# The order of steps in the input projection of a hybrid RWKV-7 and forgetting-attention decoder

## The diff under test

Only the list changes; the work on each engine is the same. The scaling by `a` (`la_mul`) and the clamp (`kss_max`) of a key tile move from behind the next wide tile to between its second and third quarter. The four narrow query tiles stand in a row, with the logs and exponentials of the key sums behind them. `key_norm` 0 and 1 move behind the first value tile, `key_norm` 2 and 3 into the second. The four FoX sums, two of which stood behind one value tile and two behind the next, are spread over the value tiles, and the scalings and the query step move later. A wide tile's place for VectorE and for the plan of the ring is its last quarter.

```diff
--- before.py
+++ after.py
@@ -757,19 +757,21 @@
     out += wide(K0 + 2) + [("tanh", None), ("key_mix", 1)]
     out += wide(K0 + 3) + [("lw", 0), ("la", 0), ("key_mix", 2)]
     out += wide(FK0) + [("lw", 1), ("la", 1), ("kss", 0), ("key_mix", 3), ("lw_scan", 0)]
+    each = lambda kind, *ns: [(kind, n) for n in ns]
     for f in range(3):
         later = [("lw", f + 2), ("la", f + 2)] if f + 2 < FT else []
-        out += wide(FK0 + 1 + f) + later + [("kss", f + 1), ("la_mul", f), ("kss_max", f), ("lw_scan", f + 1)]
-    each = lambda kind, *ns: [(kind, n) for n in ns]
-    out += wide(FF0) + [("la_mul", 3), ("kss_max", 3), ("fox_square", 0)]
-    out += nar(FQ0, FQ0 + 1) + each("kss_log", *range(FT)) + each("kss_exp", *range(FT)) + each("key_norm", 0, 1)
-    out += nar(FQ0 + 2, FQ0 + 3) + [("query_square", None), ("forget", 0)]
-    out += wide(FV0) + [("forget_exp", None), ("forget_log", None), ("fss", 0), ("fox_square", 1), ("fss", 1), ("fox_square", 2)]
-    out += each("fss_exp", 0, 1) + each("key_norm", 2, 3)
-    out += wide(FV0 + 1) + [("fss", 2), ("fox_square", 3), ("qss", None), ("fss", 3)] + each("fss_exp", 2, 3) + [("qss_exp", None)]
-    out += each("fss_mul", 0, 1) + [("forget", 1)]
-    out += wide(FV0 + 2) + each("fss_mul", 2, 3) + [("query", None), ("mids", None)]
-    out += wide(FV0 + 3) + [("past", None), ("mids_exp", None)]
+        w = wide(FK0 + 1 + f)
+        out += w[:2] + [("la_mul", f), ("kss_max", f)] + w[2:] + later + [("kss", f + 1), ("lw_scan", f + 1)]
+    w = wide(FF0)
+    out += w[:2] + [("la_mul", 3), ("kss_max", 3)] + w[2:] + [("fox_square", 0)]
+    out += nar(*range(FQ0, FQ0 + FT)) + [("query_square", None), ("forget", 0)]
+    out += each("kss_log", *range(FT)) + each("kss_exp", *range(FT))
+    out += wide(FV0) + [("forget_exp", None), ("forget_log", None)] + each("key_norm", 0, 1) + [("fss", 0), ("fox_square", 1)]
+    w = wide(FV0 + 1)
+    out += w[:2] + [("fss", 1), ("fox_square", 2)] + each("fss_exp", 0, 1) + each("key_norm", 2, 3) + w[2:]
+    out += [("fss", 2), ("fox_square", 3), ("qss", None)]
+    out += wide(FV0 + 2) + [("fss", 3)] + each("fss_exp", 2, 3) + [("qss_exp", None)] + each("fss_mul", 0, 1) + [("forget", 1)]
+    out += wide(FV0 + 3) + each("fss_mul", 2, 3) + [("query", None), ("mids", None), ("past", None), ("mids_exp", None)]
     out += nar(*range(R0, R0 + FT)) + nar(LG0) + [("own_mix", None)]
     out += wide(V0) + [("lg_sigmoid", None), ("v_mix", 0), ("rkp", None)]
     out += wide(V0 + 1) + [("g2", None), ("v_mix", 1)]
```

## The computation

```python
x = x + 0.5 * swiglu_ffn(x, ffn1_norm, ffn1_wg, ffn1_wu, ffn1_wd)
h = rms_norm(x, mix_norm)
p = h @ w_in                       # RWKV columns | FoX q, k, v, forget | two gates
p_a, q, k, v, f_logit, g_a, g_b = jnp.split(p, [c1, c2, c3, c4, c5, c6], axis=-1)
# RWKV branch: token shift, then per key head
kk = k * k_k
kk = kk / jnp.maximum(jnp.sqrt(jnp.sum(kk * kk, axis=-1, keepdims=True)), 1e-12)
k = k * (1.0 + (a - 1.0) * k_a)
# FoX branch
q = rms_norm(q, fox_q_norm)
k = rms_norm(k, fox_k_norm)
logf = jax.nn.log_sigmoid(f_logit + fox_b_f)
...
merged = jax.nn.sigmoid(g_a) * (y_a @ w_o_a) + jax.nn.sigmoid(g_b) * (y_b @ w_o_b)
x = x + merged @ w_out
x = x + 0.5 * swiglu_ffn(x, ffn2_norm, ffn2_wg, ffn2_wu, ffn2_wd)
```

## The kernel as it stood

| what | value |
|---|---|
| median of 3 runs | 944.35 us (941.62 to 944.81) |
| the profiled execution | 941.73 us, span of its slowest core 939.9 us |
| spans of the cores | 897.8 to 939.9 us, mean granted clock 0.935 to 0.907 |
| PE busy | 839.3 us (89% of the span) |
| DVE busy | 530.5 us (56%) |
| ACT busy | 257.6 us (27%) |
| POOL busy | 51.1 us (5%) |

### Its profile

One profiled execution on the slowest core, in us unless ns is written; L12 is line 12 of the kernel. 1 busy time (PEld: TensorE's weight loads), 2 busy tenths in 40 slices (PEclk: granted clock), 3 DMA queues, 4 the chain that ended last, 5 costly groups with the idle time before them and its releaser, 6 DMA issues. The chain is left out here.

```text
span 939.9 us, 15178 instructions; the slowest of 8 cores (897.8 to 939.9 us)
## 1 busy us (share of the span) xinstructions
PE 839.3 (89%) x6494; PEld 727.6 (77%) x6494; DVE 530.5 (56%) x820; ACT 257.6 (27%) x390; POOL 51.1 (5%) x58
## 2 busy tenths in 40 slices
PE   3999999999999999978886996889669987779998
PEld 3999999999999999978885895769425654446664
DVE  5555544555445555737555484531694324868986
ACT  4311100111001112212115412543432102547784
POOL 0000000000000000080000002000050031000000
PEclk9999999999999999998997997855577788789999
DMA  8233252222322222331114122000083245969992
GB/s 266 73 94 98 82 182 90 91 85 79 107 93 89 92 85 94 102 119 56 61 30 137 37 81 63 1 1 1 22 313 94 77 154 169 380 206 307 333 370 100
DMA packets 34795, 115.39 MB, mean 123 GB/s; under 512 B 5912, under 2 KB 6680, under 8 KB 34728
## 3 DMA queue, kind: packets, MB, share of 16 engines
q1 hardware_dynamic: 31512, 104.95, 33.8%
q0 software_dynamic: 3072, 9.44, 3.2%
q10 hardware_dynamic: 144, 0.04, 0.0%
HBM read 113.54 MB, written 0.87 MB: 122 GB/s over the span
## 5 line engine op out<-in xcount | busy, mean ns | idle before, releaser
L242 PE MATMUL ring<-f_nh,wide_hi_f 128*128 128x260 f32 x992 | 288.2, 291 | 27.2 <-DVE wide_lo_f L230 23.0
L244 PE MATMUL ring<-f_nh,wide_lo_f 128*128 128x260 f32 x992 | 285.5, 288 | 2.3 <-issue 2.3
L243 PE MATMUL ring<-f_nl,wide_hi_f 128*128 128x260 f32 x992 | 285.0, 287 | 2.7 <-issue 2.7
L242 PEld LDWEIGHTS ring<-f_nh,wide_hi_f 128*128 128x128 f32 x992 | 192.5, 194 | 28.7 <-issue 20.0
L244 PEld LDWEIGHTS ring<-f_nh,wide_lo_f 128*128 128x128 f32 x992 | 192.3, 194 | 3.6 <-issue 3.6
L243 PEld LDWEIGHTS ring<-f_nl,wide_hi_f 128*128 128x128 f32 x992 | 192.5, 194 | 2.3 <-issue 2.0
L230 DVE TENSOR_TENSOR wide_lo_f<-wide_raw,wide_hi_f 128x1024 fp32r<-128x1024 f32 (+1 forms) x86 | 103.2, 1200 | 3.0
L242 PE MATMUL ring<-f_hh,wide_hi_f 128*128 128x260 f32 x352 | 99.5, 283 | 0.0
L244 PE MATMUL ring<-f_hh,wide_lo_f 128*128 128x260 f32 x352 | 99.4, 282 | 0.0
L243 PE MATMUL ring<-f_hl,wide_hi_f 128*128 128x260 f32 x352 | 99.3, 282 | 0.0
L228 DVE CAST wide_hi_f<-wide_raw 128x1024 fp32r<-128x1024 f32 (+1 forms) x86 | 58.0, 674 | 24.3 <-DMA wide_raw<-in_up 8.6
(11 more groups left out here) (358 smaller groups left out, 1171.7 us busy)
## 6 DMA issues: line engine op xcount, KB each, us to landing
wide_raw<-in_up SPq DMA_DIRECT2D x44, 512.0 KB, 3.7
stream_raw<-in_up SPq DMA_DIRECT2D x34, 512.0 KB, 8.0
wide_raw<-in_w_in SPq DMA_DIRECT2D x27, 512.0 KB, 3.5
stream_raw_early<-in_w_gate SPq DMA_DIRECT2D x16, 512.0 KB
wide_raw<-in_down SPq DMA_DIRECT2D x16, 448.0 KB, 3.3
stream_raw_early<-in_down SPq DMA_DIRECT2D x11, 512.0 KB, 5.9
stream_raw<-in_down SPq DMA_DIRECT2D x11, 512.0 KB, 10.0
stream_raw_early<-in_up SPq DMA_DIRECT2D x10, 512.0 KB, 10.0
```

Of the source, the lines that this page charges most:

```text
L242: self.nc.tensor.matmul(out, wh, hi[:, k, c], start=k == 0, stop=False)
L243: self.nc.tensor.matmul(out, wh, lo[:, k, c], start=False, stop=False)
L244: return self.nc.tensor.matmul(out, wl, hi[:, k, c], start=False, stop=k == kn - 1)
```

## Forecast, written ahead of the run

TensorE's order of work was taken as the bound: 16.9 us of waits removed, plus 5.0 us of clock returned, less 5.0 us for new waits and half clock, gave 16.9 us off 944.35: 927 us, range 919 to 938.

## On the chip

Run time went down by 4.0%.

The changed kernel took 906.94 us (median of 4 executions, lowest 902.38), the kernel before beside it 944.58 us: ratio 0.960, 95% interval 0.950 to 0.970. The profiled execution took 909.29 us; its slowest core, core 2, spanned 907.5 us.

The account below looks back on a forecast made before the run.

Parts of the forecast that it names:

- The clamp: Projection: clamping key sums ahead of the wide tile's own evacuation frees its slot in time, removing two TensorE waits, 5.9 us.
- The split of the first value tile: Projection: narrow tiles no longer behind key norms, so VectorE splits the first value tile before TensorE asks, removing 7.4 us.
- The FoX sums: Projection: sums set apart remove two waits, 3.6 us; the second sum newly waits about 2.4 us for its square.
- The late split of the RWKV value tile: Projection, VectorE: two key scalings, the query and the 4.42 us scan make the next split about 1.1 us late.
- The clock: Projection: of 8.1 us lost to granted clock, 5 us counted back; 1.5 us at half clock behind new waits.
- shift whole: After the projection: all later stages follow its end and shift unchanged, so 944.35 - 16.9 gives 927.4 us.
- The expected worst case: Later stages: shifted, they meet a lower granted clock and give back more than the gain, ending near 948 us; slower 0.06.

## Looking back

### Why the prediction was wrong in size

**Main cause of the outcome.** The new order takes 20 us out of the projection in the mean over the cores (18 to 23 us, core by core). The order used to let TensorE stand three times: for a clamp of the key sums that VectorE did late, for the split weights of the first value tile, which VectorE made behind key norms, and between sums of the FoX keys that share one buffer for squares. TensorE's waits there fell from 16.9 to 2.7 us on the slowest cores, and the clock, 0.95, 0.78 and 0.94 in three stretches between the second FoX key tile and the last FoX value tile, became 1.00, which gave 6.0 us more; the three stretches fell by 7.9, 9.9 and 3.3 us, and the one behind them grew by 0.9. The mean span over the eight cores fell by 23.0, 19.8 and 18.7 us on three occasions. The fall measured, from 944.6 to 906.9 us, holds 17 us more than that. They do not come from the order of steps as far as the runs show: on the two later occasions the same two kernels were 21.2 and 15.5 us apart.

**The forecast.** 927 us was forecast, 16.9 us below 944.35, with a range of 919 to 938; 906.9 us was measured. The direction and the mechanism held, the time lay outside the range.

**The clamp.** The prediction put 5.9 us on the two key sums that waited for a ring slot until VectorE had clamped the sum before. Right: with the clamp alone moved into the next wide tile, that wait was gone and the stretch from the second FoX key tile to the forget tile fell from 31.3 to 23.4 us. The 2.0 us beyond the wait are clock (0.95 to 1.00).

**The split of the first value tile.** It put 7.4 us on the key norms that stood ahead of it on VectorE. Right as a wait: it vanished with the four narrow query tiles in a row, as the only edit too. But that edit alone took only 5 us off the mean core, since ScalarE's roots then delay the FoX sums, whose waits grew from 3.6 to 7.1 us.

**The FoX sums.** It counted 3.6 us of waits gone, and a new one of 2.4 us. The new one measured 2.0 us. What it missed is that the spread also avoids the longer wait that the row of narrow tiles would make: with clamp and narrow tiles moved and the sums left in pairs those waits were 7.1 us (4.9 and 2.2) and the projection 129.8 us, against 122.5 us with them spread.

**The late split of the RWKV value tile.** Forecast at 1.1 us, for the scan of 4.42 us ahead of it; measured 0.7 us.

**The clock.** This term of the sum was mis-sized. 5 us were counted back and 1.5 us lost again behind the new waits, 3.5 net; 6.0 us came back. On the core measured, the new waits of 2.0 and 0.7 us left the clock at 1.00; four of the eight cores lost 1.6 us in the stretch of the value tiles (25.2 against 23.6 us), so the 1.5 us were right for those. With new waits of 2.7 us where 3.5 were counted, this is the whole difference between the 16.9 us forecast and the 20.2 us that the projection lost. The kernel before shows the fall and rise: after the 7.4 us wait the clock was 0.50 from 504 to 508 us and 1.00 from 512 to 521 us. The Trainium skill, "TensorE: Matmul & The Clock Gate", section "What's actually happening", says that the throttled clock is the default and activity lifts it; by that rule removed waits return clock as well, and the trace agrees, 0.78 to 1.00 where the 7.4 us wait went.

**The step that failed.** It is the step from the projection to the time: the prediction let all later stages "shift whole" and took 16.9 us from 944.35, one occasion's slowest core. They do shift whole in the mean: mixing took 196.0 us before and 196.5 us after, the last stage 150.7 and 150.6 us. But the time is that of the slowest of eight cores, and mixing takes 184 to 212 us on different cores of one execution, for the same work, longer where TensorE is granted less clock (0.80 to 0.71). Ahead of the projection one die is late besides: its cores came to the second key tile at 424 to 435 us in all eight traces, those of the other die at 416 to 418. The maximum thus lies above the mean by an amount that differs from execution to execution: in the mean 24 (one execution), 20 and 18 us on the three occasions for the kernel before, 11, 19 and 19 us for the change. On the first occasion the kernel before drew a large one and the change a small one; of the 32.4 us between the slowest cores of the two traces 21.8 lie in the projection, 6.3 ahead of it and 4.0 in mixing. So most of the 20 us by which the time came out below the forecast is luck as far as the runs show, and no merit of the change: the forecast's own terms, waits and clock, were short by only 3.3 us. The forecast started from one occasion's slowest core and allowed 8 us downwards; the two later medians of the change, 917.2 and 922.1 us, lie on either side of the range's lower bound of 919.

**What stays open.** Why the change's first executions (902 to 909 us) all lay below nearly all later ones (904 to 925), and the four of the kernel before beside them (942 to 951) in the upper part of theirs or above it (mostly 927 to 945), isn't settled. The two later occasions were on different chips; chance and a difference of chips are both possible. What sets which core gets the lower clock in mixing, and which die comes late to the projection, was not tried either. The expected worst case, that later stages meet a lower clock and give the gain back, did not occur in the mean.

### What to carry to other kernels

When all cores do the same work and the time is the slowest core's, forecast the change per core from its stage, and give the range the spread of the maximum, read from the cores' spans; judge parts by the stage's length and the mean span, where 8 us show plainly that the time itself hides. A step in a shared order list costs what stands behind it on every engine: the narrow tiles in a row freed VectorE from the wait for the roots, but put the roots ahead of the FoX sums on ScalarE, and it took half a wide tile between two sums that share one buffer to make that edit pay. Count waits at more than their length where the clock falls behind them: here 14.2 us of waits removed gave 20.2 us.

### What the runs showed of the hardware

The same 1684 matmuls of an irregular stage took 184 to 212 us on different cores of one chip at a mean granted clock of 0.80 to 0.71, while from 60 to 380 us, in the dense first stage, all cores were granted 1.00. Two waits of 2.9 us each were followed by a mean clock of 0.95 or 0.90 over the 31 to 33 us around them, and by 1.00 once they were gone. A table load on ScalarE of the kernel before, core 3, between two activations:

```profile
493.07 0.23 ACT L1027 ACTIVATE t_pn<-ring 128x73 f32<-128x73 f32 x1 [1.55 <-PE ring L1118]
493.32 1.28 ACT L1077 ACT_TABLE_LOAD   x1
494.61 2.21 ACT L1077 ACTIVATE p_roots<-p_roots 128x520 f32<-128x520 f32 x4
```

The load took 1.28 us, began 0.02 us after the activation before it ended, and the next activation began 1.29 us after the load's start. The Trainium skill, "ScalarE: Activation LUTs", section "What ACT_TABLE_LOAD costs", has about 1283 ns for the load, which the trace bears out, and a drain of about 1380 ns besides, for which these rows leave no room: here the switch cost 1.3 us.
